# Three transformer blocks: the split of the weights' low part issued on GpSimd instead of VectorE

### What does this kernel compute?

```python
for i in range(2):                       # first_block
    h = rms_norm(x, attn_norm[i])
    x = x + (stick_breaking_mixer if i == 0 else diff_mixer)(h, w_in[i], w_out[i], ...)
    x = x + swiglu_ffn(rms_norm(x, ffn_norm[i]), w_gate[i], w_up[i], w_down[i])   # 1024 -> 2816 -> 1024
...
u = rmsnorm(x, norm_mix)                 # second_block
(pool_v, q, k, v, f_logit, z, xbc, dt_raw, gate_logits) = split_columns(u @ w_in)
merged = g0 * (pool_mixer(...) @ p_pool) + g1 * (forgetting_attention(...) @ p_attn) + g2 * (ssd_mixer(...) @ p_ssd)
x = x + merged @ w_out
x = x + conv_ffn(rmsnorm(x, norm_ffn), ffn_up, ffn_conv_w, ffn_conv_b, ffn_down)
return rmsnorm(x, norm_final)
```

### What does the change do?

GpSimd gets a list of its own: a loop over all 361 units, in their order, in which it waits for hi_ready and computes the same subtraction into w_lo, then increments lo_ready. All calls of split in VectorE's list are taken out, and the starting credit of lo_ready is given by GpSimd. The order of everything else stays, on each engine.

```diff
+        @block.gpsimd
+        def _(pool):
+            pool.sem_inc(lo_ready, CREDIT)
+
+            def split(u):
+                pool.wait_ge(hi_ready, u.of(1, 1))
+                pool.tensor_tensor(w_lo[u.slot][:, :, :], raw[u.slot][:, :, :], w_hi[u.slot][:, :, :].bitcast(f32),
+                                   ALU.subtract).then_inc(lo_ready, 1)
+            with pool.Fori(0, UNITS // 2) as i:
+                split(At(0, i, 2))
+                split(At(1, i, 2))
+            if UNITS % 2:
+                split(At(UNITS - 1))
...
         @block.vector
         def _(dve):
             dve.sem_inc(evac, CREDIT)
-            dve.sem_inc(lo_ready, CREDIT)
...
-            def split(u):
-
-                dve.wait_ge(hi_ready, u.of(1, 1))
-                dve.tensor_tensor(w_lo[u.slot][:, :, :], raw[u.slot][:, :, :], w_hi[u.slot][:, :, :].bitcast(f32),
-                                  ALU.subtract).then_inc(lo_ready, 1)
...
                     if not last:
                         qkv_tile(n + 1, 0)
-                        split(u + 2)
                         qkv_tile(n + 1, 1)
                     softplus(n, 1)
                     if not last:
                         qkv_tile(n + 1, 2)
-                        split(u + 3)
                         values(n + 1)
-                        split(u + 4)
                     output(n)
...
                     maxima(n, 0)
                     maxima(n, 1)
-                    split(u + 1)
                     mix(n, 0)
                     mix(n, 1)
```

More of the change, by code:

```diff
@@ L848, in residual @@
                 dve.memset(sq_sum[:, :], 0.0).then_inc(sq_sums, 1)
[L850 to L855, removed]
-                            split(u + 1)
-                    residual_tile(f + v0, u, f, f + r0, gain, last)
-                    if not end:
-                        split(u + 2)
-                by_two(dve, KT, one)
+                by_two(dve, KT, lambda f, last: residual_tile(f + v0, f.scale(per) + u0, f, f + r0, gain, last))
             def stick_breaking(u0, v0):
@@ L897, in pair @@
                 def pair(n, last):
-                    u = n.scale(3) + (u0 + 3)
                     softplus(n, 0)
@@ L906, in pair @@
                         qkv_tile(n + 1, 2)
-                        split(u + 3)
                         values(n + 1)
-                        split(u + 4)
                     output(n)
-                split(At(u0))
-                split(At(u0 + 1))
                 prepare()
                 dve.wait_ge(rs_ready, 2)
[L915 to L918, removed]
+                for j in range(3):
+                    qkv_tile(At(0), j)
                 values(At(0))
-                split(At(u0 + 3))
                 finish_preparing()
-                split(At(u0 + 4))
                 by_two(dve, KT, pair)
@@ L1014, in head @@
                     maxima(n, 3)
-                    if not last:
-                        split(u + 2)
                     mix(n, 2)
@@ L1034, in differential @@
                 qkv_tile(At(0), 0)
-                split(At(u0 + 2))
                 qk_gain(At(0), 0)
@@ L1091, in pooling @@
                         src, k = dst, 2 * k
-                    split(At(U_POOL + g + 2))
                     if g:
@@ L1119, in forget_and_dt @@
                     s.did(dve.tensor_scalar(fd_z[r, :], fd_z[r, :], cols[r, C_FDB:C_FDB + 1], None, ALU.add))
-                split(At(U_FD + 2))
                 fox_tile(0, 0)
@@ L1126, in forget_and_dt @@
                 s.did(dve.scalar_tensor_tensor(fd_z[32:48, :], fd_z[32:48, :], 0.0, fd_l[32:48, :], ALU.max, ALU.add))
-                split(At(U_FOX + 2))
                 s.settle()
@@ L1173, in forgetting @@
                     fox_tile(0, j)
-                split(At(U_FOX + 3))
                 values(0)
                 for n in range(4):
-                    u = U_FOX + 3 * (n + 1)
                     for a in range(2):
@@ L1181, in forgetting @@
                             maximum(H, i)
-                        split(At(u + 1 + a))
                         for i in range(NB):
@@ L1190, in forgetting @@
                         fox_tile(n + 1, 2)
-                    split(At(u + 3))
                     if n < 3:
@@ L1227, in bc_tiles @@
                         causal_conv(8 + BC_TILES[3], At(V_BC + 3), At(U_BC + 3), 3)
-                        split(At(U_SSD + 1))
                     dve.wait_ge(bc_tr, 2 * g + 1)
@@ L1232, in bc_tiles @@
                     dve.tensor_copy(CB[g][:, :], S[0][:, :]).then_inc(bc_kept, 1)
-                    if g == 0:
-                        split(At(U_SSD))
             def ssd():
@@ L1266, in ssd @@
                 x_tile(0)
-                split(At(U_SSD + 2))
                 z_tile(0)
@@ L1271, in ssd @@
                     g = n // 4
-                    split(At(U_SSD + 2 * n + 3))
                     for a in range(2):
@@ L1281, in ssd @@
                         dve.tensor_tensor(L[a][:, :], L[a][:, :], CB[g][:, :], ALU.mult).then_inc(sd_G, 1)
-                    split(At(U_SSD + 2 * n + 4))
                     if n < KT - 1:
@@ L1318, in merge, with one @@
             def merge():
-                def one(f, last, post=(), first=False):
+                def one(f, last, post=()):
                     s = Steps(dve, mg_step, f.scale(4) + 1)
@@ L1325, in one @@
                         dve.tensor_tensor(g_raw[b % 2][:, :], lin[v.slot][:, :], rsB[:, :], ALU.mult).then_inc(evac, 1)
-                        if not (first and b == 0):
-                            split(u0 + (2 * b + 2))
                         for n in post[4 * b:4 * b + 2]:
@@ L1339, in one @@
                             s.settle()
-                        split(u0 + (2 * b + 3))
                         for n in post[4 * b + 2:4 * b + 4]:
@@ L1345, in one @@
                     s.did(dve.tensor_tensor(m_lo[:, f.ds(), :], m_sum[:, :], m_hi[:, f.ds(), :].bitcast(f32), ALU.subtract))
-                one(At(0), False, list(range(KT)), True)
+                one(At(0), False, list(range(KT)))
                 one(At(1), False)
```

1 line of the change is left out of this document (removed).

### Where does the old version spend its time?

One profiled execution on the slowest core, in us unless ns is written; L12 is line 12 of the kernel. 1 busy time (PEld: TensorE's weight loads), 2 busy tenths in 40 slices (PEclk: granted clock), 3 DMA queues, 4 the chain that ended last, 5 costly groups with the idle time before them and its releaser, 6 DMA issues.

```text
span 2402.8 us, 29251 instructions
## 1 busy us (share of the span) xinstructions
PE 2331.8 (97%) x10380; PEld 1822.8 (76%) x10380; DVE 1421.9 (59%) x2264; ACT 769.2 (32%) x1165; POOL 0.2 (0%) x4
## 2 busy tenths in 40 slices
PE   8999989999999999899999999989989999999998
PEld 5777668888876666688888876768868877888886
DVE  5555464545446888645454475567754456888744
ACT  4545432222224444222222222225532223222222
POOL 0000000000000000000000000000000000000000
PEclk9999999999999999999999999999989999999999
DMA  4111123333331111233333321122223332333332
GB/s 133 44 47 40 44 67 93 95 99 91 97 98 53 53 52 53 62 97 91 101 95 91 95 72 44 49 57 61 55 64 99 96 99 81 96 99 93 101 96 84
DMA packets 368644, 188.38 MB, mean 78 GB/s; under 512 B 8968, under 2 KB 368185, under 8 KB 368569
## 3 DMA queue, kind: packets, MB, share of 16 engines
q1 hardware_dynamic: 368569, 187.36, 27.2%
HBM read 185.24 MB, written 2.10 MB: 78 GB/s over the span
## 4 chain that ended last, share of the span: by engine, by line
PE 85%; DVE 9%; ACT 3%; issue 2%; DMA 0%; DVEq 0%; SPq 0%; ACTq 0%
PE lin L1499 71%; PE S L1521 2%; PE ob L1547 2%; PE S L1532 1%; PE S L1536 1%; PE S L1759 1%; PE ob L1774 1%; DVE w_lo L822 1%; PE ob L1631 1%; DVE dmax L931 1%; DVE soft L883 1%; ACT soft_t L553 0%; PE S L1600 0%; DVE prob L944 0%; ACT soft_t L551 0%
## 5 line engine op out<-in xcount | busy, mean ns | idle before, releaser
L515 ACT ACTIVATE w_hi<-raw 128x1024 fp32r<-128x1024 f32 x361 | 381.0, 1056 | 855.6 <-PE lin L1499 847.7
L822 DVE TENSOR_TENSOR w_lo<-raw,w_hi 128x1024 fp32r<-128x1024 f32 x361 | 440.9, 1222 | 214.5 <-ACT w_hi L515 213.3
L1499 PE MATMUL lin<-h_hi,w_hi 128*128 128x512 f32 x1928 | 493.3, 398 | 7.3 <-DVE exact L1390 2.8
L1499 PE MATMUL lin<-h_lo,w_hi 128*128 128x512 f32 x1928 | 479.7, 391 | 0.0
L1499 PE MATMUL lin<-h_hi,w_lo 128*128 128x512 f32 x1928 | 478.1, 390 | 0.0
L1499 PEld LDWEIGHTS lin<-h_hi,w_hi 128*128 128x128 f32 x1928 | 361.7, 189 | 92.4 <-issue 11.2
L1499 PEld LDWEIGHTS lin<-h_lo,w_hi 128*128 128x128 f32 x1928 | 360.7, 188 | 76.1 <-issue 1.5
L1499 PEld LDWEIGHTS lin<-h_hi,w_lo 128*128 128x128 f32 x1928 | 360.9, 188 | 74.9 <-issue 0.5
L1499 PE MATMUL lin<-gu_hi,w_lo 128*128 128x512 f32 x528 | 134.9, 395 | 0.0
L1499 PE MATMUL lin<-gu_lo,w_hi 128*128 128x512 f32 x528 | 134.9, 395 | 0.0
L1499 PE MATMUL lin<-gu_hi,w_hi 128*128 128x512 f32 x528 | 134.9, 395 | 0.0
(11 more groups left out here) (305 smaller groups left out, 2468.6 us busy)
## 6 DMA issues: line engine op xcount, KB each, us to landing
raw<-in_w_in_dram SPq DMA_DIRECT2D x108, 512.0 KB, 3.8
raw<-in_w_gate_dram SPq DMA_DIRECT2D x44, 512.0 KB, 3.8
raw<-in_w_up_dram SPq DMA_DIRECT2D x44, 512.0 KB, 3.8
raw<-in_ffn_up_dram SPq DMA_DIRECT2D x44, 512.0 KB, 3.8
raw<-in_w_down_dram SPq DMA_DIRECT2D x32, 512.0 KB, 3.8
raw<-in_w_out_dram SPq DMA_DIRECT2D x24, 512.0 KB, 3.9
raw<-in_ffn_down_dram SPq DMA_DIRECT2D x16, 512.0 KB, 4.1
raw<-in_w_down_dram SPq DMA_DIRECT2D x16, 384.0 KB, 3.3
```

Source lines behind the costliest of these rows:

```text
L515: act.activation(w_hi[u.slot][:, :, :], raw[u.slot][:, :, :], ACT.Copy).then_inc(hi_ready, 1)
L822: dve.tensor_tensor(w_lo[u.slot][:, :, :], raw[u.slot][:, :, :], w_hi[u.slot][:, :, :].bitcast(f32), ALU.subtract).then_inc(lo_ready, 1)
L1499: ins = pe.matmul(acc, (wh, wh, wl)[part][:, k, :], (hi, lo, hi)[part][:, k0 + k, :], start=first and part == 0 and k == 0, stop=last and ...
```

### How long did it take before?

| | |
|---|---|
| time, median of 3 runs (lowest to highest) | 2404.53 us (2403.24 to 2409.25) |
| the profiled execution, and its span | 2404.53 us, 2402.8 us |
| TensorE busy | 2331.8 us, 97% |
| VectorE busy | 1421.9 us, 59%; of it the splits 440.9 us |
| ScalarE busy | 769.2 us, 32% |
| GpSimd busy | 0.2 us |
| DMA | 188.38 MB, mean 78 GB/s |
| mean granted TensorE clock | 0.987 of full speed |

### Did it help?

Change in run time: +3.5%.

Four runs of the changed kernel gave a median of 2489.78 us (2488.38 to 2491.22), four of the kernel before on the same chip 2406.1 us (2403.24 to 2409.25). The ratio is 1.035, 95% interval 1.0335 to 1.0365: 84 us slower, where 56 had been forecast.

A forecast was written before the change was run, and what follows sets the result against it. TensorE, busy 97% of the span, was taken as the bound, with at most 24 us to gain from VectorE. Terms of 30 + 9 + 22 - 5 = +56 us on 2404.5 gave 2460 us, range 2400 to 2510.

The forecast's parts named there:

- The duration: One split on GpSimd: between 1.22 and 2.4 us, upper end taken; below the 4.5 us needed to keep up.
- That a running split holds VectorE's fast copies and two-operand instructions: Wherever they meet on SBUF, one side waits for the other; priced at one whole split, 2.4 us per meeting.
- The case that the prediction names for PSUM: Convolution feed-forward: cpad operations, 1.4 us with an operand in PSUM, would not be held by a split.
- Stick-breaking, +30: Second head of seven pairs: soft_lo ends 4.3 us later behind two splits, TensorE waits; 30 us, range 13 to 40.
- the term of the clock: Stick-breaking: five matmuls slow after TensorE's idle time, 1.5 us a pair, 10 us more at the high end only.
- Differential, +9: Eight heads: o_lo and maxima late, the mix and TensorE's transpose 1.1 us later per head; 9 us, up to 24.
- Convolution feed-forward, +22: 22 pairs of units: splits push VectorE up to 2.1 us past TensorE's pace; half taken, 1.0 per pair, 22 us.
- the low end: Convolution feed-forward: splits fall wholly on cpad and VectorE's own waits, 10.3 us per pair, nothing lost.
- Elsewhere, -5: Other stages: 2.4 us gained at the start, pieces in pooling and forgetting, merge no net; -5, between -8 and +3.
- No interference: Rival, whole kernel: GpSimd runs beside VectorE without holding it, so faster, 2392 us (2380 to 2404); chance 0.16.
- the meetings lie in the slack: Rival, whole kernel: meetings cost about what the relief gives, +5 or so, 2408 us; chance 0.07.
- GpSimd as the bound: Rival, full units: a split of 6 us on GpSimd would lengthen each by 0.56 us, 170 us, 2570; chance 0.03.

The follow-up runs named there:

- shadow_read: The kernel before, all splits on VectorE, plus a split-sized subtraction that nobody needs on GpSimd behind 244 conversions; 2509.52 us.
- halves: The changed kernel with each split cut into two GpSimd instructions of 512 columns; 2443.23 us, ratio 1.0157.
- conv_order: The changed kernel with late stick-breaking conversions and, in the convolution feed-forward, ScalarE converting both units of the next pair before the silu; 2451.76 us.
- hybrid: The changed kernel with the splits of stick-breaking, differential and convolution feed-forward back on VectorE, the other 267 on GpSimd; 2408.6 us, ratio 1.0017.
- fox_ssd: The kernel before with only the 34 splits from forget gates to SSD scan (units 206 to 239) moved to GpSimd; 2394.9 us, ratio 0.9958.

### Why was the prediction right in direction and short in size?

*The duration.* Right: 2.4 us was taken, and where nothing stands in its way a split takes 2.34 to 2.41. The estimate from the Trainium skill, "GPSIMD Engine Reference", "Elementwise — side-by-side cycle accounting", was 2.25 us; the runs say 2.4.

*That a running split holds VectorE's fast copies and two-operand instructions, and not those with an operand in PSUM.* Right, and it decides the sign. soft_hi ended 2.2 us after its start, soft_lo 2.7, and qb beside a split kept its 0.68 us. The case that the prediction names for PSUM, cpad beside a split, never came up. shadow_read shows it with the splits left where they were, and halves that its length is one GpSimd instruction.

*Stick-breaking, +30.* The course was as worked out, down to the second split ahead of soft_lo: TensorE idle for 4.27 us against 0.49, so 3.8 a pair, 26.5 for seven. What failed is the term of the clock: I had left it out of the sum and put 1.5 us a pair at the high end, for five matmuls. In the traced pair 24 matmuls ran slow, for 2.8 us; over seven pairs it is 41.1 - 26.5 = 14.6 us, 2.1 a pair. My own row showed a first matmul of 0.80 us after an idle time of 3.79 us, and the idle time that I predicted was longer than that. It belonged in the sum.

*Differential, +9.* Measured 12.7, and the place was wrong. From the first o_lo to the eighth it gave 4.4 us, about 0.5 a head and not 1.1, and the transposes waited 0.3 us and not 1.1. 8.5 us came at the stage's entrance and in its first head: q_c and what follows meet splits there, the first scores wait 4.3 us for kb, and the clock is lower behind it. I had priced the repeated head and not the first, so that 9 lies near 12.7 is luck.

*Convolution feed-forward, +22.* Measured 32. Half of the bound of 2.1 us a pair was taken; it is 1.6. conv_order shows that the splits find held instructions in either order, so the low end, splits wholly on cpad and the waits, was never near. VectorE's busy share there is 88%, not near 100% (234.1 of 266 us from 2084 to 2350).

*Elsewhere, -5.* Measured -2. Pooling cost 3.1 us and the stages from the forget gates to the scan gave 8.7, where I had "pieces of a microsecond", and the merge cost 4.4, where I had no net. At the start TensorE's first product came 0.6 us earlier, not 2.4. The sum came near, its parts didn't.

*The rivals.* No interference is refuted by shadow_read, and by VectorE's durations. That the meetings lie in the slack is what hybrid does: for 267 of 361 splits it is nearly true, in feed-forwards where gu_hi goes from 427 to 2382 ns and the stage takes the same 364.5 us. For the whole kernel it is refuted, by 2490 us against its 2408. GpSimd as the bound: not seen, at 37% busy and with splits of 2.5 us against the 4.5 needed.

So 41.9 + 12.7 + 32.0 - 2.0 = 84.6 us where 30 + 9 + 22 - 5 = 56 stood. Of the 29 us between, 12 belong to the first column (14.6 of clock, less 3.5 by which the waits were shorter than the 30, and the rest around them), 10 to the convolution stage, 4 to the differential, its entrance above all, and 3 to the stages for which I had -5.

### What carries over to other kernels?

Work moved to GpSimd can hold VectorE as long as it runs, both kinds of instruction if it reads SBUF, the fast copies alone if it only writes there: ask of each stage which VectorE instruction will be wanted in that time, whether it has an operand in PSUM, and who waits for it, and count the first pass of a loop as well as the repeated one. Where the answer is bad, move the trigger (two lines of ScalarE's order gave back 40 us), cut the instruction in pieces (47 us), or leave that stage on VectorE; where VectorE reads PSUM and TensorE waits for it, the move pays, 9 us for 34 splits here. And when a forecast makes TensorE wait for microseconds, the matmuls behind the wait belong in the sum at the low clock.

### What did the runs show of the hardware that was not expected?

A GpSimd memset of 128x1024 float32 takes 0.95 us, holds fast copies and lets two-operand VectorE instructions run beside it. A GpSimd instruction waits its turn as well: the mean of all 361 splits is 2545 ns, that of the 34 in fox_ssd 2392. The subtraction of one tile from itself into plain float32, in shadow_read, took 1.89 us at its shortest, a split into fp32r 2.34 at its shortest, with the same number of elements; which of the two differences counts, operands or output type, was not tried. After the same idle time of 2.25 us TensorE's clock stayed up in two pairs and fell in five, and where it fell it did so at different matmuls of the block behind it; what decides stays open.
